# Attention probabilities turned in 32 by 32 blocks by VectorE, and value products as 32-row strips

## The chip, the cores and the metric

The kernel runs on one core of a Trainium2 chip. The metric is the device time of one execution in microseconds (us); lower is better. Five engines work side by side, each through its own list of instructions in order: TensorE (PE in the profile; its weight loads are PEld), VectorE (DVE), ScalarE (ACT), GpSimd (POOL) and SyncE (SP), which here only issues DMAs. They wait for one another through semaphores.

## The reference

Two layers (256 tokens, width 1024, float32). Each layer is a half SwiGLU block, a mixer with three branches, and a second half SwiGLU block. Only the mixer's attention is touched:

```python
# per layer: h = rms_norm(x); one projection h @ w_in, split into q, k, v and gates of the branches
# A: sparse attention over the top 64 of 256 keys, 8 heads, one shared key and value
s = jnp.einsum('bqhd,bqkd->bhqk', qb, kg)
p = masked_softmax(s, (sel <= t[None, :, None])[:, None])
return jnp.einsum('bhqk,bqkd->bqhd', p.astype(vg.dtype), vg)
# C: compressed, selected and sliding-window attention, 8 heads in 2 key groups, each softmax(q k) v
o = gb[..., 0:1] * o_c + gb[..., 1:2] * o_s + gb[..., 2:3] * o_w
# B: pooling over windows of 2, 4, 8 and 16 tokens, then a small product per group
merged = g_a * (y_a @ proj_a[l]) + g_b * (y_b @ proj_b[l]) + g_c * (y_c @ proj_c[l])
x = x + merged @ w_out[l]
```

## The kernel before

All weights stream from HBM in units of 128x2048 floats through a ring of three buffers (`raw`). A float32 product is made of three faster ones: ACT rounds a unit to `whi` (L513, two parts), DVE subtracts to get the rest `wlo` (L856, two parts), and PE multiplies hi by hi, lo by hi and hi by lo into a bank `G` (L1260 to L1262). A unit is rounded when PE has released the buffer three units earlier, and PE's product waits for DVE's subtraction.

The mixer takes 33 units. Its input projection runs as chunks of 512 columns for each of two token blocks; a chunk is 24 products. The twelve last chunks, `for k in range(12)`, bring the merge gates, which need only a tanh, and the attention is threaded between them. I call them **steps 0 to 11**. The attention is cut into 14 **batches** (`BATCHES`): for query block 0, selected and window attention with two head groups each (batches 0 to 3; 128 keys, 4 heads, a tile of 128x512) and compressed attention (batch 4; 15 keys, 8 heads); the same for query block 1 (batches 5 to 8 with 256 keys, a tile of 128x1024, and batch 9); and sparse attention (10 and 11 with 128 keys, 12 and 13 with 256). Each batch passes through every engine:

- PE `batch_scores`: scores into banks `SC0` and `SC1`, which all batches share, so scores of batch b+1 wait until DVE has read batch b (`s_drained`).
- DVE `mask_and_max` (L1058 to L1066): mask, row maximum, and so `sm` out of `SC`.
- ACT `exps` (L668): exponentials into `probs`, with row sums.
- DVE `weigh` (L1075 to L1085): one over the sum, times the gate, times `probs`.
- PE `batch_turn` (L1431): transposes of `probs` in 128x128 blocks into banks `T0` and `T1`; ACT `drain_probs` (L644) copies them to `pT`.
- PE `batch_values` (L1492, L1481): `pT` times the values into bank `O0` or `O1`.

The lists are written by hand. In step k PE does chunk, values of batch k-1, turn of batch k, scores of batch k+2. DVE does `weigh(k+1)`, `mask_and_max(k+2)` and, up to step 7, `topk_round()` (the search for the 64 best keys); ACT drains the chunk and does `exps(k+2)`. In odd steps both engines also have one weight unit at the start and one at the end (`split`), so there is one unit between any two batches. After step 11 come six products with the branches' own projections (`project`), each needing DVE's `gated` of an earlier one, then the transposes of the merged result (`turn_mg`).

Of the kernel before, what the change touches and what calls it, by code (L numbers as in the profile page):

```python
# [24 lines left out]
F32 = mybir.dt.float32  # L25
# [6 lines left out]
P = 128  # L32
# [17 lines left out]
RING = 3  # L50
# [14 lines left out]
C_IQ, C_KVC, C_KVS, C_KVW, C_QN, C_QD, C_U = 220, 476, 732, 988, 1244, 1756, 2268  # L65
# [13 lines left out]
K_CB, K_CMPB, K_VALID, K_BAND = (KC_FIRST + o for o in (0, 256, 288, 290))  # L79
# [12 lines left out]
BANK_END = {("nsa", 0): 5, ("nsa", 1): 10, ("dsa", 0): 12, ("dsa", 1): 14}  # L92
# [13 lines left out]
def turns_of(b):  # L106

    kind, qt, _ = BATCHES[b]
    if kind == "cmp":
        return [[(h, 0) for h in range(grp, 8, 2)] for grp in range(2)]  # L110
    return [[(h, kb) for h in (0, 2, 1, 3)] for kb in range(qt + 1)]


def turn_names(b):
    return [f"p{b}_{j}" for j in range(len(turns_of(b)))]


def turn_order():

    names = ["ckv", "kv", "ik", "iq", "kd", "kvc", "ksw", "qn0", "qn1", "hid", "qd0", "qd1", "gelt", "cmpo"]  # L120
    extra = {0: ["band0"], 1: ["band1"], 2: ["yb0"], 3: ["yb1"]}
    for k in range(12):
        names += turn_names(k) + extra.get(k, [])
    names += turn_names(12) + turn_names(13) + ["mg0", "mg1", "mg2", "mg3"]
    return names


TURNS = turn_order()
TURN_AT = {n: i for i, n in enumerate(TURNS)}
PER_BANK = [len(TURNS[0::2]), len(TURNS[1::2])]  # L130


def trunk(nc, x_in, pos_in, stream, small_in, w1_in, const_in, final_in, out):
    ctx = ExitStack()
    with ctx:
# [47 lines left out]
        probs = [sb("probs0", [P, 1024]), sb("probs1", [P, 1024])]  # L183
        pT = sb("pT", [P, 8, P])
# [21 lines left out]
        vc = ikd[:, 0, :, :]  # L206
# [8 lines left out]
        T = [bank("T0"), bank("T1")]  # L215
        SC = [bank("SC0"), bank("SC1")]
        O = [bank("O0"), bank("O1")]
# [31 lines left out]
        t_drained = [sem("t_drained0"), sem("t_drained1")]  # L249
# [8 lines left out]
        weighed = sem("weighed")  # L258
# [38 lines left out]
        def wait_drained(eng, l, *names, opening=None):  # L297


            last = [0, 0]  # L300
            for i in map(TURN_AT.get, names):
                last[i % 2] = max(last[i % 2], i // 2 + 1)
            if opening is not None:
                i = TURN_AT[opening]
                last[i % 2] = max(last[i % 2], i // 2)
            for b in range(2):
                if last[b]:
                    eng.wait_ge(t_drained[b], l * PER_BANK[b] + last[b])

        def turn_bank(name):  # L310
            return T[TURN_AT[name] % 2]

        def mark_drained(ins, name):
            ins.then_inc(t_drained[TURN_AT[name] % 2], 1)

# [38 lines left out]

        LIFT_GAIN = [W_G1, W_GM, W_G2]
# [7 lines left out]
        def _(sp):  # L363
# [14 lines left out]
            with sp.Fori(1, n_units // RING) as r:  # L378
                for j in range(RING):

                    sp.wait_ge(hi_done, r * RING * PARTS + (j + 1) * PARTS)
                    sp.wait_ge(lo_done, r * RING * PARTS + (j + 1) * PARTS)
                    load_unit(j, bass.ds(r * RING + j, 1))
# [16 lines left out]
        def _(pool):  # L400
# [63 lines left out]
            for l in range(L):  # L464
# [38 lines left out]
                pool.wait_ge(gz_drained, l * 24 + 10)  # L503
# [6 lines left out]
        def _(act):  # L510
# [34 lines left out]
            def square(v, tok):  # L545

                if tok:

                    act.wait_ge(x_up, (v + 1) * 4)
                    act.wait_ge(squares_done, v * 2 + 1)  # L550
                act.activation(
                    probs[0][:, :], x[:, tok, :], ACT.Square, accum_out=ss[:, tok : tok + 1]
                ).then_inc(squares_done, 1)
# [69 lines left out]
            def mixer(l):  # L623
# [36 lines left out]
                def exps(b):  # L660
                    n, nh = keys_of(b), heads_of(b)
                    w = 16 if n == N_CMP else n
                    act.wait_ge(negmax_done, l * NB + b + 1)
                    if b >= 2:

                        act.wait_ge(t_filled, filled(l, turn_names(b - 2)[-1]))
                    for hh in range(nh):
                        ins = act.activation(  # L668
                            probs[b % 2][:, hh * w : hh * w + n], sm[:, hh * w : hh * w + n], ACT.Exp,
# [3 lines left out]

                def drain_probs(b):
                    if b:

                        act.wait_ge(values_done, l * NB + b)
                    rows = N_CMP if BATCHES[b][0] == "cmp" else P
                    for j, name in enumerate(turn_names(b)):
                        n = len(turns_of(b)[j])  # L680
                        drain(
                            name, pT[0:rows, 4 * j : 4 * j + n, :].rearrange("p b q -> p (b q)"),
                            turn_bank(name)[0:rows, 0 : n * P],
                        )
# [13 lines left out]
                def split_o(branch, tok, dst, ks):  # L698

                    act.wait_ge(values_done, l * NB + BANK_END[branch, tok])  # L700
                    act.activation(
                        dst[:, ks : ks + 4, tok * P : (tok + 1) * P],
                        O[tok][:, :].rearrange("p (k t) -> p k t", k=4), ACT.Copy,
                    ).then_inc(t_hi_done, 1)
# [5 lines left out]
                for tok in range(TOKS):  # L710
                    if tok:
                        act.wait_ge(kv_squares, l * 2 + 1)
                    act.activation(
                        probs[0][:, 0:P], z[:, tok, C_CKV : C_CKV + P], ACT.Square, accum_out=sskv[:, tok : tok + 1]
# [40 lines left out]
                for j in range(2):  # L755
                    drain(
                        f"qd{j}", qdT[:, 2 * j : 2 * j + 2, :].rearrange("p a t -> p (a t)"),
                        turn_bank(f"qd{j}")[:, :],
                    )
                drain("gelt", gelT.rearrange("p y n -> p (y n)"), turn_bank("gelt")[:, 0 : 2 * ROWS])  # L760
# [4 lines left out]
                act.activation(kcT[:, 0:N_CMP], turn_bank("cmpo")[:, 0:N_CMP], ACT.Copy, scale=0.5)  # L765
                drain(
                    "cmpo", vc[0:N_CMP, :, :].rearrange("p g d -> p (g d)"), turn_bank("cmpo")[0:N_CMP, 64:192],
                    scale=0.5,
                )
                exps(1)  # L770
                split(l, at, 13)
                for k in range(12):
# [3 lines left out]
                    drain_gate(c, tok)  # L776
                    if k in (5, 10):
                        split_o("nsa", k // 10, ychi, 0)
                    drain_probs(k)
                    if k + LEAD < NB:  # L780
                        exps(k + LEAD)
                    if k < 2:
                        drain(
                            f"band{k}", pooledT[:, 2 * k : 2 * k + 2, :].rearrange("p g t -> p (g t)"),
                            turn_bank(f"band{k}")[:, :],
                        )
                    elif k < 4:
                        name = f"yb{k - 2}"
                        act.wait_ge(t_filled, filled(l, name))
                        for g in range(2):  # L790
                            gg = 2 * (k - 2) + g
                            ins = act.activation(
                                ybhi[:, gg, :], turn_bank(name)[:, g * S : (g + 1) * S], ACT.Copy,
                                scale=small[:, W_PSC + gg : W_PSC + gg + 1],
                            )
                        ins.then_inc(t_hi_done, 1)
# [3 lines left out]
                drain_probs(12)  # L800
                split(l, at, 26)
                drain_probs(13)
# [988 lines left out]
```

## Time and profile before

| | us |
|---|---|
| median of 3 runs (1225.08 to 1225.47) | 1225.21 |
| profiled execution | 1226.32 |
| its span in the trace | 1224.5 |
| PE busy | 1205.6 (98%) |
| DVE busy | 955.8 (78%) |
| ACT busy | 640.2 (52%) |

The profiled execution is 1.1 us above the median and 1.8 us longer than the span. Times in the trace count from the span's start. The mixer of the first layer lies at about 196 to 436 us and that of the second at 796 to 1036; the rows below are from the first.

### The profile page before, as it was taken

Reading aid. Unit: us, or ns where it says so; the run is one execution under the profiler, and the core shown is the slowest. Engines: PE = TensorE matmul, PEld = TensorE weight load, DVE = VectorE, ACT = ScalarE, POOL = GpSimd, SP = SyncE. Lnnn points to the kernel's source line nnn. Section 1 sums busy time; section 2 is a strip of 40 time slices with the busy share of each in tenths; the row PEclk is TensorE's granted clock in tenths of the full one; section 3 lists DMA queues with packets and bytes.
Section 4 is the critical chain, followed back from the end, with each engine's and each line's share of the span. In section 5 each row is a group of like instructions: output and inputs, shape, how many; then the busy total and the mean of one; then the engine's idle time right before and its main releaser. Section 6 shows DMA issues by size and latency. Waiting matters only on the chain.

```text
span 1224.5 us, 17782 instructions
## 1 busy us (share of the span) xinstructions
PE 1205.6 (98%) x5856; PEld 978.8 (80%) x5856; DVE 955.8 (78%) x2096; ACT 640.2 (52%) x1079; POOL 70.0 (6%) x151
## 2 busy tenths in 40 slices
PE   7999999999999999999999999999999999999996
PEld 6888888887777888888888888888877778888885
DVE  5988886657767788898798888765667686988886
ACT  5444446656765464444464444465666735444442
POOL 4300000420000000000000000024000000000000
PEclk8999999999999999999999999999999999999998
DMA  8655554543233545555555555544433354555553
GB/s 315 244 180 193 206 180 163 198 155 134 108 138 138 184 170 210 194 185 203 206 210 203 206 185 192 206 172 151 151 120 123 119 187 158 194 200 204 206 189 136
DMA packets 31587, 220.84 MB, mean 180 GB/s; under 512 B 3504, under 2 KB 4144, under 8 KB 5552
## 3 DMA queue, kind: packets, MB, share of 16 engines
q1 hardware_dynamic: 30384, 214.60, 49.0%
q10 hardware_dynamic: 1120, 5.57, 1.3%
q8 instruction: 31, 0.51, 0.2%
q14 instruction: 20, 0.16, 0.0%
q0 software_dynamic: 32, 0.00, 0.0%
HBM read 218.58 MB, written 1.05 MB: 179 GB/s over the span
## 4 chain that ended last, share of the span: by engine, by line
PE 97%; DVE 1%; DMA 1%; ACT 0%; issue 0%; ACTq 0%; SPq 0%; DVEq 0%
PE G L1260 23%; PE G L1262 23%; PE G L1261 23%; PE O L1262 3%; PE O L1260 3%; PE O L1261 3%; PE SC L1262 3%; PE SC L1261 3%; PE SC L1260 3%; PE T L1431 3%; PE SC L1441 2%; PE O L1492 2%; PE T L1276 1%; DVE wlo L856 1%; DMA raw<-stream 1%; ACT whi L513 0%
## 5 line engine op out<-in xcount | busy, mean ns | idle before, releaser
L856 DVE TENSOR_TENSOR wlo<-raw,whi 128x1024 fp32r<-128x1024 f32 x398 | 471.7, 1227 | 176.3 <-ACT whi L513 174.6
L513 ACT ACTIVATE whi<-raw 128x1024 fp32r<-128x1024 f32 x398 | 399.0, 1053 | 245.3 <-PE G L1262 120.4
L1260 PE MATMUL G<-whi,xhi 128*128 128x512 f32 x1184 | 464.4, 392 | 4.1 <-DVE xlo L880 4.1
L1262 PE MATMUL G<-whi,xlo 128*128 128x512 f32 x1184 | 458.5, 387 | 0.0
L1261 PE MATMUL G<-wlo,xhi 128*128 128x512 f32 x1184 | 458.4, 387 | 0.0
L1260 PEld LDWEIGHTS G<-whi,xhi 128*128 128x128 f32 x1184 | 223.0, 188 | 53.1 <-DVE wlo L856 4.3
L1262 PEld LDWEIGHTS G<-whi,xlo 128*128 128x128 f32 x1184 | 223.0, 188 | 45.7
L1261 PEld LDWEIGHTS G<-wlo,xhi 128*128 128x128 f32 x1184 | 223.2, 188 | 43.7
L937 DVE STREAM_TRANSPOSE shared_q<-shared_q 32x128 f32<-32x128 f32 x640 | 193.6, 303 | 8.3
L571 ACT ACTIVATE shared_q<-G,stat 128x256 f32<-128x256 f32 x88 | 41.8, 476 | 79.4 <-PE G L1262 75.7
L668 ACT ACTIVATE probs<-sm,stat 128x256 f32<-128x256 f32 (+2 forms) x128 | 51.9, 407 | 53.6 <-DVE stat L1066 53.6
L1260 PE MATMUL O<-whi,ybhi 128*128 128x512 f32 x176 | 69.1, 393 | 0.0
L1262 PE MATMUL O<-whi,yblo 128*128 128x512 f32 x176 | 68.5, 389 | 0.0
L1262 PE MATMUL SC<-whi,yblo 128*128 128x512 f32 x176 | 68.5, 389 | 0.0
L1260 PE MATMUL SC<-whi,ybhi 128*128 128x512 f32 x176 | 68.5, 389 | 0.0
L1261 PE MATMUL SC<-wlo,ybhi 128*128 128x512 f32 x176 | 68.5, 389 | 0.0
L1261 PE MATMUL O<-wlo,ybhi 128*128 128x512 f32 x176 | 68.5, 389 | 0.0
L577 ACT ACTIVATE ybhi<-shared_q 128x512 fp32r<-128x512 f32 x40 | 25.3, 633 | 74.0 <-DVE shared_q L937 74.0
L417 POOL TENSOR_TENSOR rot<-z,trig 128x64 f32<-128x64 f32 (+3 forms) x14 | 8.0, 572 | 763.4 <-ACT z L631 763.1
L926 DVE SCALAR_TENSOR_TENSOR shared_q<-shared_q,stat,G 128x256 f32<-128x256 f32 x88 | 42.3, 481 | 3.1
L1262 PEld LDWEIGHTS O<-whi,yblo 128*128 128x128 f32 x176 | 33.0, 188 | 6.9
L1261 PEld LDWEIGHTS SC<-wlo,ybhi 128*128 128x128 f32 x176 | 33.0, 188 | 6.9
(173 smaller groups left out, 990.4 us busy)
## 6 DMA issues: line engine op xcount, KB each, us to landing
raw<-stream SPq DMA_DIRECT2D x201, 1024.0 KB, 4.8
gates<-w_in ACTq DMA_DIRECT2D x2, 2048.0 KB, 8.7
x<-x_in SPq DMA_DIRECT2D x2, 512.0 KB, 7.5
out<-x SPq DMA_DIRECT2D x4, 256.0 KB, 2.0
small<-small_in ACTq DMA_DIRECT2D x2, 414.5 KB, 3.3
const<-const_in SPq DMA_DIRECT2D x1, 689.0 KB, 14.7
z<-final_in SPq DMA_DIRECT2D x1, 512.0 KB, 3.6
kvcT<-kvcT ACTq DMA_DIRECT2D x2, 255.0 KB, 3.6
```

The costliest lines, as they stand in the source:

```text
L513: act.activation(whi[s][:, c : c + PART], raw[s][:, c : c + PART], ACT.Copy).then_inc(hi_done, 1)
L571: act.activation(tg[:, tok, :], G[tok][:, 0:FCH], ACT.Tanh, scale=rs_half[:, tok : tok + 1]).then_inc(tanh_done, 1)
L577: act.activation(hThi[j].rearrange("p k t -> p (k t)"), turned, ACT.Copy).then_inc(ht_hi_done, 1)
L668: ins = act.activation(probs[b % 2][:, hh * w : hh * w + n], sm[:, hh * w : hh * w + n], ACT.Exp, scale=0.125, bias=negmax[:, hh : hh + 1] ...
L856: dve.tensor_tensor(wlo[s][:, c], raw[s][:, c], whi[s][:, c].bitcast(F32), ALU.subtract).then_inc(lo_done, 1)
L926: dve.scalar_tensor_tensor(h[:, tok, :], h[:, tok, :], rs_sq[:, tok : tok + 1], G[tok][:, FCH : 2 * FCH], ALU.mult, ALU.mult).then_inc(h_d ...
L937: ins = dve.transpose(turned[32 * c : 32 * c + 32, :, :, r, :], blocks[32 * r : 32 * r + 32, :, :, c, :])
L1260: pe.matmul(o, ahi, bhi, start=first, stop=False)
L1261: pe.matmul(o, ahi, blo, start=False, stop=False)
L1262: return pe.matmul(o, alo, bhi, start=False, stop=last)
L1431: ins = pe.transpose(t[0:rows, n * P : (n + 1) * P], src, ident)
L1441: ins = pe.matmul(SC[half][:, j * n : (j + 1) * n], qT[rows, pr, qt * P : (qt + 1) * P], kT_[rows, 0:n], start=True, stop=True)
```

## The change

The probabilities are no longer transposed by PE. After `weigh` DVE transposes the tile in place, in blocks of 32x32 (`dve.transpose`, L1125 of the changed kernel). Block (a, kk) then holds, on the 32 partitions of strip a, 32 keys against the 32 queries of strip a. The value product is made of strips: for each 32 keys kk and each strip a (those above the diagonal left out), a product with 32 rows, 64 columns of values and 128 moving columns (two batches with two heads each). Its values must lie on the strip's partitions, so SP copies each 32 rows of values to four places (`spread_nsa`, `spread_dsa`). The four strips accumulate in four banks (`TO`, which takes the place of `T0`, `T1`, `O0` and `O1`). So two batches share one run of strip products (`VALUE_GROUPS`: groups of 20, 20, 8, 52, 52, 8, 20 and 52 products, 232 for a layer), and the result of a group of batches must be drained (`o_drained`) before the next begins, as there is one set of sums now.

Around it, some work moves. The pooling products (`band`, `yb`) go from steps 0 to 3 to before and after the last chunk ahead of the steps; the turn of the sparse branch's queries (`qd`) goes from there into step 0; three of the eight `topk_round()` go from steps 5 to 7 to earlier places. The compressed values are masked by DVE into `own_v`.

```diff
+VALUE_GROUPS = [(0, 1), (2, 3), (4,), (5, 6), (7, 8), (9,), (10, 11), (12, 13)]
+VALUES_AT = {1: 0, 3: 1, 4: 2, 6: 3, 8: 4, 9: 5, 11: 6}
+        TO = ctx.enter_context(nc.psum_tensor("TO", [P, 4, 512], F32))
+        T, O = [TO[:, 0, :], TO[:, 1, :]], [TO[:, 2, :], TO[:, 3, :]]
...
@@ SP
+            def spread_nsa(c):
+                for a in range(STRIPS):
+                    sp.dma_start(nsa_v[c][strips(a), :, :], z[strips(c), :, C_V : C_V + 256]).then_inc(nsa_v_in, 16)
+            def spread_dsa(c):
+                for a in range(STRIPS):
+                    sp.dma_start(dsa_v[strips(a), :, c, :], zkv[strips(c), :, HD:P]).then_inc(dsa_v_in, 16)
...
@@ ACT, exps(b)
-                        act.wait_ge(t_filled, filled(l, turn_names(b - 2)[-1]))
+                        act.wait_ge(turned_probs, l * NB + b - 1)
...
@@ ACT, the last chunk ahead of the steps
+                exps(1)
+                for j in range(2):
+                    for g in range(2):
+                        ins = act.activation(
+                            ybhi[:, gg, :], turn_bank(f"yb{j}")[:, g * S : (g + 1) * S], ACT.Copy,
...
                 split(l, at, 13)
                 for k in range(12):
                     drain_gate(c, tok)
-                    drain_probs(k)
                     if k + LEAD < NB:
                         exps(k + LEAD)
-                    if k < 2:
-                        drain(f"band{k}", ...
-                    elif k < 4:
-                        name = f"yb{k - 2}"
...
@@ DVE, weigh(b)
-                    dve.tensor_tensor(p, p, f.unsqueeze(2).to_broadcast([P, nh, n]), ALU.mult).then_inc(weighed, 1)
+                    then(dve.tensor_tensor(p, p, f.unsqueeze(2).to_broadcast([P, nh, n]), ALU.mult))
+                    dve.transpose(turned[:, 0 : nh * w], own[:, 0 : nh * w]).then_inc(turned_probs, 1)
...
@@ PE, in place of batch_turn and batch_values
+                def strip_values(n):
+                    group = VALUE_GROUPS[n]
+                    kind, qt, _ = BATCHES[group[0]]
+                    pe.wait_ge(turned_probs, l * NB + group[-1] + 1)
+                    opens = {0: 0, 3: 1, 6: 2, 7: 3}
+                    if opens.get(n):
+                        pe.wait_ge(o_drained, l * 4 + opens[n])
+                    for kk in range(1 if kind == "cmp" else 4 * (qt + 1)):
+                        for a in range(max(0, kk - 4 * qt), STRIPS):
+                            for grp in range(2):
...
+                                ins = pe.matmul(
+                                    TO[grp * HD : (grp + 1) * HD, a, 0:P], v, p, start=n in opens and kk == 0, stop=True,
+                                    skip_group_check=True)
...
                 for k in range(12):
                     chunk(c, tok)
-                    if k:
-                        batch_values(k - 1)
-                    batch_turn(k)
+                    if k in VALUES_AT:
+                        strip_values(VALUES_AT[k])
                     if k + LEAD < NB:
                         batch_scores(k + LEAD)
```

First place: DVE's list in steps 4 and 5, from the end of a weight unit over `weigh` of a 256-key batch to the start of the next `mask_and_max`. Before:

```order
L856 TENSOR_TENSOR wlo<-raw,whi 128x1024 [waits hi_done] x2
L1075 RECIPROCAL fac<-stat 128x4 [waits exp_done]
L1083 TENSOR_TENSOR fac<-fac,sig 128x4 [waits dve_step]
L1085 TENSOR_TENSOR probs<-probs,fac 128x1024 [waits dve_step]
L1058 MEMSET stat 128x1 [waits exp_done,s_filled]
```

In the changed kernel:

```order
L893 TENSOR_TENSOR wlo<-raw,whi 128x1024 [waits hi_done]
L1112 RECIPROCAL fac<-stat 128x4 [waits exp_done]
L1120 TENSOR_TENSOR fac<-fac,sig 128x4 [waits dve_step]
L1124 TENSOR_TENSOR probs<-probs,fac 128x1024 [waits dve_step]
L1125 STREAM_TRANSPOSE probs<-probs 128x1024 [waits dve_step]
L1095 MEMSET stat 128x1 [waits exp_done,s_filled]
```

One instruction is added, between the weighing of one batch and the masking of the next, and it waits for the multiplication's end.

Second place: PE's list at the end of step 6, after the chunk's last product (`G`): values of batch 5, turn of batch 6, scores of batch 8. Before:

```order
L1492 MATMUL O<-pT,z 64x256 [waits t_drained1,t_drained0]
L1492 MATMUL O<-pT,z 64x256 x3
L1431 MATMUL T<-const,probs 128x128 [waits t_drained0,weighed]
L1431 MATMUL T<-const,probs 128x128 x3
L1431 MATMUL T<-const,probs 128x128 [waits t_drained1]
L1431 MATMUL T<-const,probs 128x128 x3
L1441 MATMUL SC<-kswT,shared_q 128x256 [waits s_drained]
L1441 MATMUL SC<-kswT,shared_q 128x256 x3
```

In the changed kernel, at the same place:

```order
L1534 MATMUL TO<-probs,z 64x128 [waits o_drained,turned_probs]
L1534 MATMUL TO<-probs,z 64x128 x51
L1487 MATMUL SC<-kswT,shared_q 128x256 [waits s_drained]
L1487 MATMUL SC<-kswT,shared_q 128x256 x3
```

The transposes are gone, and 52 strip products for batches 5 and 6 stand where step 6 and step 7 had values of one batch each; step 7 has none. The scores keep their place and their wait for DVE.

## Rows read from the trace of the kernel before

**Rows 1.** The page: the chain that ended last, by engine.

```profile
PE 97%; DVE 1%; DMA 1%; ACT 0%; issue 0%; ACTq 0%; SPq 0%; DVEq 0%
```

**Rows 2.** DVE and ACT in time, steps 5 and 6: start, length, [idle before <- releaser].

```profile
321.87 0.42 DVE L1060 CUSTOM_DVE_ANT_0 sm<-SC,const 128x256 f32<-128x256 f32 x1
...
326.70 2.36 DVE L856 TENSOR_TENSOR wlo<-raw,whi 128x1024 fp32r<-128x1024 f32 x2 [1.86 <-ACT whi L513]
...
330.53 0.42 DVE L1060 CUSTOM_DVE_ANT_0 sm<-SC,const 128x256 f32<-128x256 f32 x1
...
339.19 0.17 DVE L1060 CUSTOM_DVE_ANT_0 sm<-SC,const 128x15 f32<-128x15 f32 x1
...
323.57 0.51 ACT L668 ACTIVATE probs<-sm,stat 128x256 f32<-128x256 f32 x1 [2.74 <-DVE stat L1066]
...
325.55 1.99 ACT L513 ACTIVATE whi<-raw 128x1024 fp32r<-128x1024 f32 x2
```

**Rows 3.** The chain that ended last: start, length, PE pieces between chunks.

```profile
294.47 1.06 PE T L1598 x4
...
301.00 0.58 PE O L1492 x4
301.58 0.59 PE T L1431 x4
...
326.81 1.01 PE O L1492 x8
327.83 1.02 PE T L1431 x8
328.85 1.06 PE SC L1441 x8
...
335.62 1.01 PE O L1492 x8
```

**Rows 4.** All waits, longest in total first: us, times, longest.

```profile
DVE sm L1060 <- issue: 7.5, 10, 1.3
```

**Rows 5.** One line's instructions, step 6 and the hidden-layer product: count, ns, first and last start.

```profile
L1492 PEld LDWEIGHTS O<-pT,z x4: 132/134/136, 326.7 to 326.8; 128*64 128x64 f32 x4
...
L1544 PE MATMUL T<-gates,sm x64: 272/273/297, 254.3 to 256.0; 128*32 128x128 f32 x64
```

**Rows 6.** Groups by line and form: busy us, mean ns.

```profile
L937 DVE STREAM_TRANSPOSE shared_q<-shared_q 32x128 f32<-32x128 f32 x640 | 193.6, 303 | 8.3
...
L1085 DVE TENSOR_TENSOR probs<-probs,fac 128x1024 f32<-128x1024 f32 x12 | 14.7, 1225 | 0.4
```

**Rows 7.** Timeline, the way into the steps: DVE, then ACT, then PE.

```profile
263.51 0.29 DVE L1060 CUSTOM_DVE_ANT_0 sm<-SC,const 128x128 f32<-128x128 f32 x1 [1.34 <-issue]
...
271.07 0.28 DVE L1060 CUSTOM_DVE_ANT_0 sm<-SC,const 128x128 f32<-128x128 f32 x1
...
278.16 0.28 DVE L1060 CUSTOM_DVE_ANT_0 sm<-SC,const 128x128 f32<-128x128 f32 x1
...
288.53 0.59 ACT L644 ACTIVATE kvcT<-T 128x512 f32<-128x512 f32 x1
...
297.94 0.81 ACT L792 ACTIVATE ybhi<-T,small 128x256 fp32r<-128x256 f32 x2
...
269.78 0.71 PE L1441 MATMUL SC<-kswT,shared_q 64*128 64x128 f32 x8
```

**Rows 8.** Timeline, the way out of the steps: DVE, then PE.

```profile
372.12 0.42 DVE L1060 CUSTOM_DVE_ANT_0 sm<-SC,work 128x256 f32<-128x256 f32 x1
...
384.16 1.40 DVE L1111 SCALAR_TENSOR_TENSOR gates<-gates,G 128x512 f32<-128x512 f32 x2
...
385.25 1.09 PE L1431 MATMUL T<-const,probs 128*128 128x128 f32 x8
```

**Rows 9.** PE at the start of the run, and two stretches with PEclk, the granted clock.

```profile
13.76 0.77 PE L1260 MATMUL G<-whi,xhi 128*128 128x512 f32 x1 [4.12 <-DVE xlo L880]
...
13.70:19.30 5.60, 5.54 (x14) 4.31 (x15) 4.76 (x14) 4.22 (x8) 3.80 (x9) 0.50 0.91 356
```

More of the change, by code:

```diff
@@ L103, in heads_of, with slot_of @@
     return 8 if BATCHES[b][0] == "cmp" else 4
[L106 to L128, printed above, removed]
-TURN_AT = {n: i for i, n in enumerate(TURNS)}
-PER_BANK = [len(TURNS[0::2]), len(TURNS[1::2])]
+TURN_BANK = {
+    "ckv": 0, "kv": 1, "ik": 0, "iq": 1, "kd": 0, "kvc": 1, "ksw": 0, "qn0": 1, "qn1": 0, "hid": 1, "band0": 2, "band1": 3,
+    "gelt": 0, "yb0": 2, "yb1": 3, "cmpo": 1, "qd0": 0, "qd1": 1, "mg0": 0, "mg1": 1, "mg2": 2, "mg3": 3}
+TURNS = list(TURN_BANK)
+TURN_AT = {n: i for i, n in enumerate(TURNS)}
+TURN_NO = {n: sum(TURN_BANK[m] == TURN_BANK[n] for m in TURNS[: i + 1]) for i, n in enumerate(TURNS)}
+PER_BANK = [sum(b == k for b in TURN_BANK.values()) for k in range(4)]
+def slot_of(b):
+    kind, qt, g = BATCHES[b]
+    pair = next(n for n, group in enumerate(x for x in VALUE_GROUPS if len(x) == 2) if b in group)
+    return 2 * (pair % 2) + g
 def trunk(nc, x_in, pos_in, stream, small_in, w1_in, const_in, final_in, out):
@@ L248, in trunk @@
         t_filled = sem("t_filled")
-        t_drained = [sem("t_drained0"), sem("t_drained1")]
+        t_drained = [sem(f"t_drained{i}") for i in range(4)]
         t_hi_done = sem("t_hi_done")
@@ L698, in split_o @@
                 def split_o(branch, tok, dst, ks):
[L700 to L704, printed above, removed]
+                    act.wait_ge(values_done, l * NG + GROUP_END[branch, tok])
+                    act.activation(by_strips(dst, ks, tok), strip_sums, ACT.Copy).then_inc(t_hi_done, 1)
                 for f in range(3):
@@ L1155, in mixer @@
                 weigh(0)
+                dve.wait_ge(kc_done, l + 1)
+                own = const[:, K_OWN : K_OWN + 2].unsqueeze(2).to_broadcast([P, 2, HD])
+                mark_drained(dve.tensor_tensor(
+                    own_v, turn_bank("cmpo")[:, 64:192].rearrange("p (g d) -> p g d", g=2), own, ALU.mult), "cmpo")
                 mask_and_max(1)
+                topk_round()
+                for j in range(2):
+                    dve.wait_ge(t_hi_done, l * 10 + j + 1)
+                    for g in range(2):
+                        gg = 2 * j + g
+                        ins = dve.scalar_tensor_tensor(
+                            yblo[:, gg, :], turn_bank(f"yb{j}")[:, g * S : (g + 1) * S],
+                            small[:, W_PSC + gg : W_PSC + gg + 1], ybhi[:, gg, :].bitcast(F32),
+                            ALU.mult, ALU.subtract)
+                    mark_drained(ins, f"yb{j}")
                 split(l, at, 13)
@@ L1559, in mixer @@
                 chunk(5, 1)
+                for j in range(2):
+                    t = open_turn(f"yb{j}", f"band{j}")
+                    for g in range(2):
+                        gg = 2 * j + g
+                        ins = pe.matmul(
+                            t[:, g * S : (g + 1) * S], small[:, W_POOL + gg * P : W_POOL + (gg + 1) * P],
+                            pooledT[:, gg, :], start=True, stop=True)
+                    ins.then_inc(t_filled, 1)
                 t = open_turn("cmpo", "gelt")
@@ L1734, in _constants @@
         c[:, K_VALID + qt] = ok.any(axis=1)
+    for grp in range(2):
+        c[:, K_OWN + grp] = np.where(r // CMP_W % 2 == grp, 0.5, 0.0)
     for g, w in enumerate(WINDOWS):
```

273 lines of the change are left out of this document (134 added, 139 removed).

## Prediction

> **What bounds the kernel now.** The page puts 97% of the chain that ended last on PE [rows 1]: read alone, it says that work taken off PE comes back as time. That view names one chain. In the steps there is a second one of nearly the same length, and it shows when the timelines of DVE and ACT are read side by side [rows 2]. The reader is to follow one batch there, number 7. DVE starts to mask it at 321.87. ACT starts its exponentials at 323.57, having waited 2.74 for that ("<-DVE stat"). ACT rounds the next weight unit at 325.55, straight after. DVE starts to subtract that unit at 326.70, having waited 1.86 for it ("<-ACT whi"). Then come DVE's subtraction and weighing, 3.83 together, and at 330.53 it masks batch 8. The round closes without a word from PE: 1.70 + 1.98 + 1.15 + 3.83 = 8.66 us, and again 8.66 from 330.53 to 339.19. PE's step in the same place is 8.81 (values of one step to values of the next, 326.81 to 335.62 [rows 3]). So each of the two engines waits in every round though neither looks full on the page, and the round has 0.15 us to spare against PE.
>
> PE can't run away from the round: scores of batch b+1 need the banks that masking of batch b frees, so its lead is less than one step.
>
> **The change, part by part.**
>
> *PE, all three mixers' work of one layer.* Values go: 6 pieces of 0.58 and 8 of about 1.01. Turns go: 6 of 0.59, 8 of about 1.02 [rows 3]. Together 23.2 us. Strips come: 232 products. Their nearest row is the hidden-layer product [rows 5]: 32 products, two records each, on the four column quarters of the array, start within 1.7 us, so 0.053 each. Strips can use eight places (four row strips, two column halves); that four weight loads for the two column halves start within 0.1 us [rows 5] shows that parts of the array work at once. Eight at once would be 0.027, one alone 0.21 (four times the row). I take 0.053: 12.3 us, and 0.15 to start each of 8 groups (4 records take 0.58 and 8 take 1.01, so 0.43 for four and 0.15 of start), 1.2. PE loses 23.2 - 13.5 = 9.7 us of work in a layer (15.8 with 0.027).
>
> *The round.* Between weighing and masking stands now a transpose that waits for the weighing. No row has one of 128x1024. The one there is moves 128 elements of a partition in 303 ns; a two-input operation over the very tile takes 1225 [rows 6]. Below, it could cost no more than the row, 0.30; above, eight such rows, 2.42. I take the same pace as the operation on the same tile, 1.25 with its wait; on the line from 303 to 1225, a 128x512 then costs 0.70, a compressed batch 0.30. I take it since the 303 is what a fixed start of some 0.17 and one element at that pace give (1225 - 303 over 896 elements is 1.03 ns each).
>
> The Trainium skill (Vector Engine (DVE) Microarchitecture Reference, section 3.8) says that the reorder array in front of the engine sustains one element per cycle and lane when it transposes. By it a 1024-wide one would cost about 1.1 us beside its start, and the sum below would stay within 1 us a layer; the row of 303 fits it, no row here shows the wide one.
>
> So a 256-key round becomes 8.66 + 1.25 = 9.9 us, while PE's step falls to about 7.7 (8.81 - 2.03, and half of 52 x 0.053 in the mean, less than 0.15 of starts). DVE and ACT become the bound, and PE waits in its scores.
>
> *The way into the steps.* Two pairs of pooling products, 1.06 each less a shared start, now precede the scores of batch 1 on PE: those ended at 270.49 and end at about 272.5. Masking of batch 1 moves from 271.07 to 272.5 (+1.4) [rows 3, 7]. Then ACT has the four `ybhi` (two take 0.81, a follower starts 0.1 earlier: 1.4) before it rounds the next unit, and DVE one 0.70 transpose. Masking of batch 2 moves from 278.16 [rows 7] by 3.5, to 281.7.
>
> *The rounds of batches 2 to 12* took 372.12 - 278.16 = 94.0 us [rows 7, 8]. Added: transposes 5 x 1.25 + 4 x 0.70 + 2 x 0.30 = 9.65. Taken away: ACT's pooling drains, which stood between exponentials and rounding, two `kvcT` of 0.59 and two pairs of `ybhi` of 0.81, less 0.1 of overlap each, 2.4 [rows 7]; and DVE's waits for scores: 7.5 us in 10 times over both layers [rows 4], 3.75 in each, of which 1.34 fall to batch 0, ahead of these rounds [rows 7], so 2.4. Net +4.9. Masking of batch 13 moves by 3.5 + 4.9 = 8.4, to 380.5.
>
> *The way out.* From there the same engines carry on: exponentials, rounding, subtraction, `gated`, weighing of batch 13 with another 1.25, draining of the sums, another unit, `gated`. That last began at 384.16 and frees the second branch's projection after its first half, at 384.85; it now does at 384.85 + 8.4 + 1.25 = 394.5. PE began that projection at 386.3, after its last turns [rows 8]: +8.2. Behind it the values of batch 13 (1.0) no longer stand between projections: +7.2. From there to the end of the layer nothing is changed, and no slack is left to win it back (PE and DVE alternate there).
>
> *Hidden at no cost.* The 32 copies of values on SP's queue in a layer lie ahead of loads of units that are wanted a round or more later; three `topk_round` that move fill DVE's waits for rounding, both where they were (1.86 [rows 2]) and where they go. ACT loses its copies of turned probabilities, which lay in its 2.74 of waiting [rows 2]: no gain. If copies should hold up a load, whole rounds would slip; nothing in the rows asks for that.
>
> **The sum.** +7.2 in each of two layers: +14.4. On the profiled execution's 1226.3 that gives 1240.7, a span of 1238.9; the median lies 1.1 lower, 1225.2, so **1239.6 us**. Under 0.2% (2.5 us) a measurement of this kernel can't tell from no change.
>
> **Rivals.**
>
> *PE remains the bound.* The page's reading: 9.7 to 15.8 us a layer come back, 1194 to 1206 us. For it: 97% of the chain. Against it: two rounds in succession of 8.66 in which neither engine waits for PE. It needs a round that doesn't grow, and since PE's step would be 7.7, one that shrinks by a ninth. 0.08.
>
> *Flat transposes.* At 0.30 whatever the width, the 13 on the path (11.6 us as I take them) cost 3.9, and +7.2 turns into -0.5 a layer: 1224. A 128x1024 transpose of about 0.35 us decides the sign; cheaper ones (two elements at once) end faster than before by a few us. 0.15 for all that ends below 1233.
>
> *Dear transposes.* At eight rows for a wide one (2.42, and 1.2 for 512) they add 6 x 1.17 + 5 x 0.5 = 9.5 a layer: 1258. Nothing in the 303 rules it out. 0.10.
>
> *The clock falls.* At the run's start PE had waited 4.12 us, and its next products ran at a granted clock of 0.50, the 1.2 GHz level, 14 records in 5.6 us [rows 9], 0.4 each where the 24 products of a step's chunk take 5.7 us (329.91 to 335.62 [rows 3]), 0.24 each. PE's new waits are some 3 us long, around steps 5 and 7 and before the second half of the first projection. In the steps the round covers a slow chunk. In the projection 24 products cost up to 5 us more, some of it in the wait: +2 to +5 a layer, 1244 to 1250, more with dear transposes. The Trainium skill (TensorE: Matmul & The Clock Gate, Part 1) calls the low level the default that activity lifts, which goes with these rows. 0.13.
>
> *Strips that don't overlap.* At 0.21 each, 49 us a layer: PE gains 27 of work, 1279. Rows 5 speak against it. 0.04.
>
> **How the numbers follow.** The forecast, 1233 to 1250 without a fallen clock: 0.50. The range of 8 in 10 leaves out the PE rival, the strips and the outer parts of the two on transposes: 1226 to 1258, from nearly flat transposes to eight rows for one. Faster by over 0.2%: the PE rival 0.08 and a third of the flat case, 0.13. Same: 0.05, the rest of it near 0.30. Slower: 0.82.
>
> **What would show it.** On the page: busy PE falls by 20 us or more while the span grows; the chain gets long shares of DVE and ACT lines. A 128x1024 transpose at 1.2 us, 128x512 at 0.7. Masking of batches 6, 7 and 8 about 9.9 us apart, without idle time before it; PE idle before scores and before the first projection's second half; strips of 52 in 1.5 to 2.9 us. I am wrong if maskings lie under 8.7 apart, if PE has no idle time in steps 4 to 11, or if the merge's first transposes come less than 5 us later in the layer than before.

## The result and the profile after

The changed kernel takes 1241.43 us (median of 4 runs, 1239.44 to 1241.93), the one before on the same chip 1225.27: ratio 1.0126, 95% interval 1.0114 to 1.0138. It is slower by 16.2 us, 8.1 in each of two layers. Forecast were 1239.6 and 7.2 a layer.

The page of the changed kernel: busy time of PE and DVE, the granted clock in 40 slices, and the chain that ended last by engine.

```profile
PE 1192.0 (96%) x6448; PEld 975.5 (79%) x6448; DVE 980.0 (79%) x2127; ACT 614.9 (50%) x1037; POOL 73.1 (6%) x151
...
PEclk9999999999899999999999999999999999999998
...
PE 77%; DVE 13%; ACT 6%; issue 3%; DMA 1%; ACTq 0%; DVEq 0%; SPq 0%
```

[rows 1] had PE 97%. A fifth of the chain now belongs to DVE and ACT, and in a slice within the first layer's steps the granted clock is under 0.9 (the "8" in the middle of the line PEclk; the kernel before has an 8 in its first and its last slice only).

The timeline of the changed kernel in steps 4 to 7, DVE, then ACT, then PE; it answers to [rows 2, 3].

```profile
313.56 0.42 DVE L1097 CUSTOM_DVE_ANT_0 sm<-SC,const 128x256 f32<-128x256 f32 x1
...
322.33 1.25 DVE L1125 STREAM_TRANSPOSE probs<-probs 128x1024 f32<-128x1024 f32 x1
323.50 0.65 DVE L1130 TENSOR_TENSOR yclo<-TO,ychi 128x512 fp32r<-128x512 f32 x1
324.08 0.42 DVE L1097 CUSTOM_DVE_ANT_0 sm<-SC,const 128x256 f32<-128x256 f32 x1
...
328.84 2.36 DVE L893 TENSOR_TENSOR wlo<-raw,whi 128x1024 fp32r<-128x1024 f32 x2 [3.09 <-ACT whi L559]
...
332.78 1.25 DVE L1125 STREAM_TRANSPOSE probs<-probs 128x1024 f32<-128x1024 f32 x1
333.96 0.42 DVE L1097 CUSTOM_DVE_ANT_0 sm<-SC,const 128x256 f32<-128x256 f32 x1
...
325.79 0.51 ACT L720 ACTIVATE probs<-sm,stat 128x256 f32<-128x256 f32 x1 [5.50 <-DVE stat L1103]
...
327.77 1.99 ACT L559 ACTIVATE whi<-raw 128x1024 fp32r<-128x1024 f32 x2
...
315.08 1.13 PE L1487 MATMUL SC<-kswT,shared_q 64*128 64x256 f32 x8 [2.80 <-DVE stat L1097]
316.14 0.64 PE L1306 MATMUL G<-whi,xhi 128*128 128x512 f32 x1
...
324.30 2.08 PE L1534 MATMUL TO<-probs,z 32*64 32x128 f32 x104 [0.84 <-DVE yclo L1130]
```

The reader follows batch 7 once more. DVE masks it at 324.08, right behind what stands ahead of it. ACT takes it 1.71 later, having waited 5.50, and rounds a unit at 327.77. DVE subtracts from 328.84, weighs, transposes at 332.78, and masks batch 8 at 333.96: 9.88 us (8.66 before), without idle time ahead of a mask. PE stands still for 2.80 us ahead of the scores of batch 7 (315.08), and for 0.84 ahead of the strips of batches 5 and 6 (324.30); in the kernel before it is idle for 0.13 us in the whole mixer (196 to 436). Masks 5 to 8 are 9.95, 10.52 and 9.88 apart; 9.9, 10.5 and 9.9 would be the round with a 1.25 transpose and, in the middle one, the draining of sums (0.65).

To set the two kernels side by side, an operation far ahead of the edits is needed, since the start of a run varies: ACT's drain of one chunk, at 254.43 before and at 251.41 after. Before, with PE's first transposes of the merge, and the first mask of the second layer:

```profile
254.43 0.69 ACT L631 ACTIVATE z<-G,stat 128x512 f32<-128x512 f32 x1 [0.65 <-PE G L1262]
...
406.52 1.03 PE L1431 MATMUL T<-const,gates 128*128 128x128 f32 x8
...
863.20 0.28 DVE L1060 CUSTOM_DVE_ANT_0 sm<-SC,const 128x128 f32<-128x128 f32 x1 [1.34 <-issue]
```

After, with the masks of batches 0, 1, 2 and 13 between:

```profile
251.41 0.69 ACT L677 ACTIVATE z<-G,stat 128x512 f32<-128x512 f32 x1 [0.65 <-PE G L1308]
...
261.49 0.29 DVE L1097 CUSTOM_DVE_ANT_0 sm<-SC,const 128x128 f32<-128x128 f32 x1 [2.50 <-issue]
...
270.60 0.29 DVE L1097 CUSTOM_DVE_ANT_0 sm<-SC,const 128x128 f32<-128x128 f32 x1
...
279.89 0.29 DVE L1097 CUSTOM_DVE_ANT_0 sm<-SC,const 128x128 f32<-128x128 f32 x1
...
378.29 0.42 DVE L1097 CUSTOM_DVE_ANT_0 sm<-SC,work 128x256 f32<-128x256 f32 x1
...
411.55 1.03 PE L1477 MATMUL TO<-const,gates 128*128 128x128 f32 x8
...
869.26 0.28 DVE L1097 CUSTOM_DVE_ANT_0 sm<-SC,const 128x128 f32<-128x128 f32 x1 [2.50 <-issue]
```

Counted from that drain, with before from [rows 7, 8]:

| | before | after | later by | predicted |
|---|---|---|---|---|
| mask of batch 0 | 9.08 | 10.08 | 1.00 | not spoken of |
| mask of batch 1 | 16.64 | 19.19 | 2.55 | 1.4 |
| mask of batch 2 | 23.73 | 28.48 | 4.75 | 3.5 |
| mask of batch 13 | 117.69 | 126.88 | 9.19 | 8.4 |
| merge's first transposes | 152.09 | 160.14 | 8.05 | 7.2 |
| mask 0 to mask 0 of the next layer | 599.69 | 607.77 | 8.08 | 7.2 |

So 4.75 us arise on the way in, 4.44 in the rounds of batches 2 to 12, and 1.14 are given back on the way out.

The groups of the changed kernel for the transposes (line, form, count, busy us, mean ns):

```profile
L1125 DVE STREAM_TRANSPOSE probs<-probs 128x1024 f32<-128x1024 f32 x12 | 14.9, 1246 | 0.4
...
L1125 DVE STREAM_TRANSPOSE probs<-probs 128x512 f32<-128x512 f32 x12 | 8.5, 712 | 0.4
...
L1125 DVE STREAM_TRANSPOSE ikd<-cmp_probs 128x128 f32<-128x128 f32 x4 | 1.2, 311 | 0.1
```

The three disputed prices are 1.25, 0.71 and 0.31, where 1.25, 0.70 and 0.30 were taken.

### The profile page after: what moved, and what is told of

Read it like the earlier page. It is cut to its first block, busy times and chain, and to the rows that moved or that the text cites. A ratio compares the mean times of both kernels' runs of the same rounds, so it can differ in the third digit from the quotient of the medians.

```text
span 1237.7 us, 18921 instructions
## 1 busy us (share of the span) xinstructions
PE 1192.0 (96%) x6448; PEld 975.5 (79%) x6448; DVE 980.0 (79%) x2127; ACT 614.9 (50%) x1037; POOL 73.1 (6%) x151
## 4 chain that ended last, share of the span: by engine, by line
PE 77%; DVE 13%; ACT 6%; issue 3%; DMA 1%; ACTq 0%; DVEq 0%; SPq 0%
PE G L1306 19%; PE G L1308 18%; PE G L1307 18%; DVE wlo L893 6%; PE TO L1308 3%; PE TO L1306 3%; PE TO L1307 3%; PE SC L1308 3%; PE SC L1307 3%; PE SC L1306 3%; ACT probs L720 3%; ACT whi L559 2%; DVE probs L1124 2%; DVE sm L1097 2%; PE TO L1322 1%
## 5 line engine op out<-in xcount | busy, mean ns | idle before, releaser
L720 ACT ACTIVATE probs<-sm,stat 128x128 f32<-128x128 f32 (+1 forms) x96 | 42.5, 444 | 91.1 <-DVE stat L1103 91.1
L1306 PE MATMUL TO<-whi,ybhi 128*128 128x512 f32 x176 | 69.1, 393 | 0.0
L1308 PE MATMUL TO<-whi,yblo 128*128 128x512 f32 x176 | 68.5, 389 | 0.0
L1307 PE MATMUL TO<-wlo,ybhi 128*128 128x512 f32 x176 | 68.5, 389 | 0.0
L1308 PEld LDWEIGHTS TO<-whi,yblo 128*128 128x128 f32 x176 | 33.1, 188 | 6.9
```

The costliest lines, as they stand in the source:

```text
L720: ins = act.activation(p[:, hh * w : hh * w + n], sm[:, hh * w : hh * w + n], ACT.Exp, scale=0.125, bias=negmax[:, hh : hh + 1], accum_out ...
L1306: pe.matmul(o, ahi, bhi, start=first, stop=False)
L1307: pe.matmul(o, ahi, blo, start=False, stop=False)
L1308: return pe.matmul(o, alo, bhi, start=False, stop=last)
```

## The experiments

The round theory is the prediction's: mask, exponentials, rounding, subtraction, weighing and, new, the transpose close a loop between DVE and ACT, and this loop sets the steps. Its rival is that PE's chain (strips, starts, a fallen clock) costs the time. The spacing of masks tells them apart beside the totals. All times are medians; the kernel before gave 1225.2 to 1225.4 beside each set.

| run | us | masks 2 to 3 | masks 7 to 8 | masks 2 to 13 |
|---|---|---|---|---|
| before | 1225.3 | 7.65 | 8.66 | 94.0 |
| changed | 1241.4 | 7.92 | 9.88 | 98.4 |
| changed, no wide transposes | 1220.9 | 7.17 | 8.59 | 89.0 |
| changed, two transposes | 1266.1 | 8.66 | 11.15 | 107.8 |
| changed, few strips | 1242.1 | 7.92 | 9.88 | 98.4 |
| before with transposes added | 1242.5 | 8.40 | 9.94 | 100.9 |
| changed, weigh first | 1219.4 | 6.93 | 8.88 | 87.7 |
| before, weigh first | 1225.6 | 7.56 | 8.77 | 93.4 |
| changed, reordered | 1201.6 | 6.94 | 6.68 | 81.3 |
| before, reordered | 1225.4 | 7.57 | 8.77 | 93.4 |
| reordered, few strips | 1203.3 | 6.94 | 6.68 | 81.2 |
| reordered, no wide transposes | 1199.3 | 6.23 | 7.16 | 79.8 |

In the reordered kernel short and long rounds alternate (6.68 and then 8.89); there the last column is the one to compare.

**The wide transposes left out.**

```diff
-                    then(dve.tensor_tensor(p, p, f.unsqueeze(2).to_broadcast([P, nh, n]), ALU.mult))
-                    dve.transpose(turned[:, 0 : nh * w], own[:, 0 : nh * w]).then_inc(turned_probs, 1)
+                    ins = dve.tensor_tensor(p, p, f.unsqueeze(2).to_broadcast([P, nh, n]), ALU.mult)
+                    if kind == "cmp":
+                        then(ins)
+                        ins = dve.transpose(turned[:, 0 : nh * w], own[:, 0 : nh * w])
+                    ins.then_inc(turned_probs, 1)
```

> The changed kernel without its twelve wide transposes a layer; the values' products then read the probabilities as they lie, so the branch outputs are not the reference's, with as many products as before. Round theory (DVE and ACT set the steps): each 256-key round falls from 9.9 to about 8.7 us, each 128-key round by 0.7, so masks of batches 6, 7, 8 start 8.7 us apart; 6 x 1.25 + 6 x 0.71 = 11.7 us a layer go, of which at most 1 stays with PE where it becomes the bound: 1241.4 - 22 = 1219, between 1216 and 1223. PE theory (PE's own chain, the strips or the fallen clock cost the time): 1239 to 1242.

1220.94 us, ratio to before 0.9959 (0.9945 to 0.9974); masks 7 and 8 are 8.59 apart. 20.5 of the 23.4 us that the transposes last come back: they lie on the path.

**The wide transposes done twice.**

```diff
+                    if kind != "cmp":
+                        then(dve.transpose(turned[:, 0 : nh * w], own[:, 0 : nh * w]))
                     dve.transpose(turned[:, 0 : nh * w], own[:, 0 : nh * w]).then_inc(turned_probs, 1)
```

> The changed kernel with each wide transpose done twice in place, the second behind the first; the second turns the probabilities back, so the branch outputs are not the reference's. Round theory: 11.7 us more a layer, all of it on the path, so 1241.4 + 23.4 = 1265, between 1262 and 1270; masks of batches 6, 7, 8 start 11.1 us apart. If DVE still had room in the steps: under 1250.

1266.12 us, ratio 1.0337 (1.0320 to 1.0354): +24.7 for another 23.5 of transposes. DVE, busy for 79% of the span, has no room here.

**Most strips left out.**

```diff
-                    for kk in range(1 if kind == "cmp" else 4 * (qt + 1)):
+                    for kk in range(1):
```

> The changed kernel with only the first eight strip products of each group of batches (64 of 232 in a layer), so the branch outputs are not the reference's. By the trace 52 products take 2.1 us, so PE loses about 6.7 us of work in a layer. Round theory: PE only waits longer for the masks; the strips of the last group (52 to 8, 1.7 us) lie on the way out, where DVE's gates are waited for anyway: 1241.4 less at most 2, 1239 to 1242. PE theory: 13 us less, 1228.

1242.13 us, ratio 1.0136 (1.0119 to 1.0153); the masks lie as in the changed kernel. PE does less and waits longer. The PE theory wanted 1228.

**The transposes alone, in the kernel before.**

```diff
-                    dve.tensor_tensor(p, p, f.unsqueeze(2).to_broadcast([P, nh, n]), ALU.mult).then_inc(weighed, 1)
+                    then(dve.tensor_tensor(p, p, f.unsqueeze(2).to_broadcast([P, nh, n]), ALU.mult))
+                    dve.transpose(spare[:, 0 : nh * w], probs[b % 2][:, 0 : nh * w]).then_inc(weighed, 1)
```

> The kernel before, with one thing added: behind each weighing DVE also transposes the weighed probabilities into a spare tile that nobody reads; PE's turns follow that transpose. PE's work is as before. Round theory: 256-key rounds go from 8.66 to 9.9 us, above PE's step of 8.8; 9.65 us of transposes in the rounds and 1.25 with batch 13, less the waits of DVE for scores (2.4) and what was slack: 7 to 9 us a layer, 1225.3 + 16 = 1241, between 1238 and 1245. PE theory: DVE has room beside PE, 1225 to 1228.

1242.54 us, ratio 1.0145 (1.0128 to 1.0162), rounds of 9.94. So the transposes alone cost what the whole change costs, though PE has all its old work here: in the changed kernel the lighter PE and the moved work together bring about 1 us. The two sums are alike, but not their parts. From mask 0 to mask 2 this run takes 16.2 us and the changed kernel 18.4 (14.7 before), from mask 2 to mask 13 they take 100.9 and 98.4 (94.0 before): the change also moves pooling work out of the rounds and onto the way in.

**One order changed: DVE weighs ahead of the subtraction.** In `after` and, with the same lines, in `before`.

```diff
                 for k in range(12):
-                    if tok:
-                        split(l, at, 2 * c + 2)
                     weigh(k + 1)
+                    if k:
+                        split(l, at, 13 + k)
...
-                    if tok and k < 11:
-                        split(l, at, 2 * c + 3)
```

> The changed kernel with one order changed on DVE: in the steps the weighing and transpose of a batch stand ahead of the subtraction of the weight unit, not behind it. No work is added or left out. Round theory: ACT's rounding of the unit (1.15 us) now runs beside weighing and transpose and leaves the round: mask 1.5 + exponentials 2.0 + weighing and transpose 2.8 + subtraction 2.3 = 8.7 us instead of 9.9 for 256 keys, 6.9 instead of 7.9 for 128 keys; 11 rounds x 1.0 to 1.15 = 10 to 12 us a layer: 1241.4 - 21 = 1220, between 1214 and 1226. If what counts is DVE's amount of work or PE's chain: 1239 to 1242.

> The kernel before with the same order changed on DVE (weighing ahead of the subtraction of the unit). Its PE stands idle for only 0.1 us in the whole mixer, its step is 8.8 us, its round 8.66. Round theory: the round falls to 7.5 us, PE's step stays the bound, nothing comes of it: 1223 to 1226. If DVE's order were worth something by itself (as it would be if it saved work or queueing there): 10 us or more less, as in the changed kernel.

The changed kernel falls to 1219.40 us, ratio 0.9946 (0.9929 to 0.9962); the kernel before stays at 1225.59, ratio 0.9999 (0.9990 to 1.0009). No instruction is added or dropped, so it isn't DVE's amount of work that counts, but what stands in the loop: ACT's rounding left it, and the round went from 9.88 to 8.88. The timeline of DVE in this run, the round from batch 7 to batch 8:

```profile
321.12 0.42 DVE L1097 CUSTOM_DVE_ANT_0 sm<-SC,const 128x256 f32<-128x256 f32 x1
...
324.92 0.18 DVE L1112 RECIPROCAL fac<-stat 128x4 f32<-128x4 f32 x1 [2.14 <-ACT probs L720]
326.59 1.25 DVE L1125 STREAM_TRANSPOSE probs<-probs 128x1024 f32<-128x1024 f32 x1
327.76 2.32 DVE L893 TENSOR_TENSOR wlo<-raw,whi 128x1024 fp32r<-128x1024 f32 x2
330.00 0.42 DVE L1097 CUSTOM_DVE_ANT_0 sm<-SC,const 128x256 f32<-128x256 f32 x1
```

The subtraction has no wait in front of it any more; the one that is left, 2.14 for the exponentials, replaces 3.09 for exponentials and rounding. In the kernel before the round doesn't fall to the 7.5 us that the loop alone would take: it stays at 8.77, since PE's step holds it.

**Two orders changed.** For odd batches ACT also rounds ahead of the exponentials. (In `before`, the same two edits.)

```diff
@@ DVE
-                    if tok:
-                        split(l, at, 2 * c + 2)
                     weigh(k + 1)
+                    if tok:
+                        split(l, at, 2 * c + 2)
@@ ACT
+                    if tok:
+                        split(l, at, 2 * c + 3)
                     if k + LEAD < NB:
                         exps(k + LEAD)
-                    if tok:
-                        split(l, at, 2 * c + 3)
```

> The changed kernel with two orders changed in the steps. For even batches DVE weighs and transposes ahead of the subtraction of the unit. For odd batches, whose unit PE has released before their scores, ACT rounds that unit ahead of the exponentials, so that DVE subtracts it while ACT takes the exponentials. No work is added or left out. Round theory: even rounds 8.7 us (256 keys), odd rounds 1.5 + 2.3 + 2.8 = 6.6; two rounds take 15.3, no more than PE's two steps (2 x 7.7), so PE becomes the bound and its 14 us of idle time in a layer's steps and way out mostly go: 1241.4 - 28 = 1213, between 1206 and 1220, below the kernel before. PE theory: 1239 to 1242.

> The kernel before with the same two orders changed as in the reordered changed kernel. Nothing is left out. PE theory of the kernel before (its PE is idle for 0.1 us in the mixer): nothing comes of it, 1224 to 1227, so that the gain of the reordered changed kernel is that of the change itself. If the reordering were worth something alone: 1210 or less.

The changed kernel with these orders takes 1201.58 us, ratio to before 0.9800 (0.9784 to 0.9816): faster than both kernels. The expectation (1206 to 1220) counted PE's idle time alone; products at the low clock had lengthened its busy time, and that goes too: with the same products PE is busy for 1180.2 us instead of 1192.0. The kernel before with them: 1225.41, ratio 1.0001 (0.9991 to 1.0010). Three stretches of a layer, the changed kernel (PE's busy time first, the granted clock third from the end):

```profile
310.00:340.00 30.00, 24.01 (x204) 18.55 (x203) 21.52 (x56) 13.91 (x34) 0.00 (x0) 0.89 0.30 106
340.00:374.00 34.00, 31.13 (x292) 23.56 (x291) 21.58 (x75) 17.50 (x53) 0.00 (x0) 1.00 0.35 125
374.00:394.00 20.00, 14.63 (x149) 10.95 (x148) 17.17 (x28) 9.81 (x18) 0.00 (x0) 0.91 0.35 116
```

and the reordered one:

```profile
310.00:340.00 30.00, 29.51 (x339) 22.84 (x338) 26.12 (x82) 19.03 (x53) 0.00 (x0) 1.00 0.37 132
340.00:374.00 34.00, 34.00 (x304) 26.82 (x303) 28.52 (x70) 21.58 (x49) 0.00 (x0) 1.00 0.42 152
374.00:394.00 20.00, 19.90 (x92) 16.15 (x89) 18.21 (x23) 6.87 (x8) 0.00 (x0) 1.00 0.60 210
```

PE is full again: 14.2 us idle in these 84 us become 0.6. The change does free PE; its gain had gone into waits for DVE. The time is the one that the rival "PE remains the bound" gave (1194 to 1206): it lacked only a round short enough.

**What bounds the reordered kernel.** The edits for few strips and for no transposes, made on it.

> The reordered changed kernel (ACT rounds ahead of the exponentials for odd batches, DVE weighs ahead of the subtraction for even ones) with only the first eight strip products of each group (64 of 232 in a layer), so the branch outputs are not the reference's. If PE is now the bound, the 6.7 us of strips that go in a layer come back, as far as the rounds (15.3 us for two, against PE's 14.5 then) let them: 1201.6 - 8, between 1190 and 1197. If the rounds are still the bound: 1201 to 1202, as the same edit gave nothing without the reordering.

> The reordered changed kernel without the twelve wide transposes of a layer; the values' products read the probabilities as they lie, so the branch outputs are not the reference's. If PE is now the bound, the transposes lie in DVE's waits and their removal gives nothing: 1200 to 1202, against the 20 us that it gave without the reordering. If the rounds are still the bound: 10 us or more, under 1192.

Few strips: 1203.30 us, ratio 0.9817 (0.9801 to 0.9834), no gain, where 1190 to 1197 was expected. The masks lie as in the reordered kernel, two rounds taking 15.57 us in both, and PE waits again: it is busy for 26.57 of the 30 us from 310 at a granted clock of 0.95. No transposes: 1199.32, ratio 0.9787 (0.9771 to 0.9804), 2.3 less, where nothing was expected and 20.5 had come without the reordering; 97% of its chain is PE. So calling PE the bound there was half right: loop and PE's chain are of nearly one length, as in the kernel before, and relief of either alone brings 0 to 2 us.

**The way in.** First the pooled sums behind the weight unit on ACT and DVE, then DVE's subtractions of them moved on behind the mask of batch 2.

```diff
@@ ACT, both runs
+                split(l, at, 13)
                 for j in range(2):
...
-                split(l, at, 13)
@@ DVE, first run
+                split(l, at, 13)
                 for j in range(2):
                     dve.wait_ge(t_hi_done, l * 10 + j + 1)
...
-                split(l, at, 13)
@@ DVE, second run: that loop in step 0
                         mask_and_max(k + LEAD)
+                    if k == 0:
+                        for j in range(2):
...
```

> The changed kernel with the four roundings of the pooled sums on ACT, and the four subtractions on DVE, moved behind the weight unit that follows them on the way into the steps. No work is added or left out. Round theory (what is late on the way in is late at the end of the layer): DVE gets that unit 1.4 us earlier, its subtraction then covers ACT's four roundings, batch 2 is masked 1.2 to 1.4 us earlier and so is all behind it: 1241.4 - 2.6 = 1238.8, between 1237.5 and 1240. If the steps had slack to take up a late start: 1241 to 1242.

> As the run with the pooled sums behind the weight unit, and DVE's four subtractions of the pooled sums (1.65 us) moved on once more, behind the mask of batch 2, where DVE waits 1.43 us for ACT's rounding in the changed kernel. No work is added or left out. Round theory (a late start is carried to the end of the layer, and so is an early one): the round from batch 1 to batch 2 takes 7.8 us instead of 9.3, the next one 0.2 more, the rest as before: 1.25 us less a layer, 1241.4 - 2.5 = 1239.0, between 1237.8 and 1240. If the steps had slack to take up a late start: 1241 to 1242.

The first: 1241.67 us, ratio 1.0132 (1.0115 to 1.0149), no gain. What the expectation overlooked shows in DVE's list of the changed kernel:

```profile
274.24 1.66 DVE L1207 SCALAR_TENSOR_TENSOR yblo<-TO,small,ybhi 128x256 fp32r<-128x256 f32 x4 [1.20 <-ACT ybhi L815]
275.84 2.36 DVE L893 TENSOR_TENSOR wlo<-raw,whi 128x1024 fp32r<-128x1024 f32 x2
```

DVE's own four subtractions (1.66) fill the wait for the unit. With the unit first they stand bare behind it, and batch 2 is masked 9.49 after batch 1 (9.29 in the changed kernel). The second run puts them where DVE waits anyway: 7.92 to mask 2, 8.09 instead of 7.92 to mask 3, 1239.66 us, ratio 1.0116 (1.0099 to 1.0133), 1.8 us below the changed kernel where 2.5 was expected. The two sets of runs overlap (1238.23 to 1240.47 against 1239.44 to 1241.93), so the totals alone don't show so small a gain. The traces do: from mask 0 to mask 0 of the next layer this run takes 606.54 us (263.37 to 869.91), the changed kernel 607.77, so that masks that come 1.2 us earlier are still 1.2 us earlier at the layer's end.

## Why the prediction was right

**The round.** Shown by five runs. The transpose is the one addition to the loop: without it the rounds are 8.59, with two 11.15, in the kernel before with nothing else 9.94; with ACT's rounding taken out of the loop they are 8.88, and with fewer strips they stay at 9.88. From mask 2 to mask 13 the change cost 4.44 us where +4.9 was summed. "About 9.9 apart" for batches 6, 7 and 8 left out the draining of sums between 6 and 7 (10.52), which the kernel before has there too (9.26).

**The transposes' price** (the choice that decided the sign) was 1.25 and 0.71. From 512 to 1024 elements it grows by 1.04 ns an element, from the 303 of [rows 6] 1.03 had been inferred. By the rule from the Trainium skill (Vector Engine (DVE) Microarchitecture Reference, section 3.8), one element per cycle and lane, the prediction estimated about 1.1 us for 1024 elements beside the start. The trace agrees: 1246 ns less the some 180 that the two widths leave as a start are 1.07 us.

**PE's work.** The strips take 2.08 us for 52 products, 1.13 for 20, 0.47 for 8: 10.6 us a layer, where 13.5 was taken, from 0.053 a product; 52 in 2.08 are 0.040. So PE loses 12.6 us a layer, inside the 9.7 to 15.8. PE's step of "about 7.7" was added up wrongly, since 8.81 - 2.03 + 1.38 is 8.2; with the measured 2.08 for two steps it is 7.8, so that what hung on it stands. The page's busy PE fell by 13.6 us, not by the 20 or more that was announced, because products at the low clock count longer; in the reordered kernel, without such stretches, it is 1180.2, 25.4 below the 1205.6 of before.

**The step that was mis-sized is the way in**: 4.75 instead of 3.5, 1.25 too little, of which the rounds, at 4.44 instead of 4.9, gave back 0.46. That the total missed by no more than 0.85 a layer is in this part luck: the two errors have opposite signs. Of the 1.25, 1.00 is one thing. The prediction counted the two pairs of pooling products ahead of the scores of batch 1 (now 1.8 us of PE, L1616), not the two pairs that now stand ahead of those of batch 0, where the two turns of `qd` were: 2.0 us for 1.0, so mask 0 comes 1.00 later.

From mask 0 to mask 1 it is 1.55 later, where 1.4 was summed. The changed kernel, PE, then DVE, up to mask 1 at 270.60:

```profile
260.72 0.71 PE L1487 MATMUL SC<-kswT,shared_q 64*128 64x128 f32 x8
...
267.10 1.89 PE L1616 MATMUL TO<-kvcT,small 128*128 128x256 f32 x8
...
269.73 0.71 PE L1487 MATMUL SC<-kswT,shared_q 64*128 64x128 f32 x8
...
269.78 0.71 DVE L1125 STREAM_TRANSPOSE probs<-probs 128x512 f32<-128x512 f32 x1
270.42 0.25 DVE L1199 TENSOR_TENSOR ikd<-TO,const 128x128 f32<-128x128 f32 x1
```

Counted from mask 0, PE's scores end 8.95 us behind it (6.99 before), 2.0 later, as the prediction had it. DVE comes to its mask 0.16 after their end: behind the transpose of batch 0, the drain of the compressed values that it took over from ACT, and a weighing that was 0.66 slower (below). What DVE adds there is small. In the run without the wide transposes, which takes 0.64 out of DVE's list at this place, mask 1 follows mask 0 by 9.01 instead of 9.11: PE's scores stand only 0.10 us behind.

The rest of the way in was right: 2.20 from mask 1 to mask 2, summed as 2.1. The way out gave back 1.14, summed as 1.2.

**The clock.** It fell where the prediction had placed it. In the changed kernel, two of the first layer's three stretches at the low clock, behind PE's waits (same columns as above):

```profile
316.40:319.80 3.40, 3.40 (x9) 2.61 (x9) 1.55 (x3) 3.40 (x8) 0.00 (x0) 0.51 0.00 0
...
380.70:384.80 4.10, 4.10 (x11) 3.23 (x12) 1.68 (x2) 4.10 (x10) 0.00 (x0) 0.58 0.00 0
```

PE had stood still for 2.80 and for 2.69 us before, and then ran at the 1.2 GHz level. The third (336.8 to 340.2, granted 0.50) comes behind a wait of 2.36 in step 7. The price of +2 to +5 a layer on the way out did not come due, and the rows there say why (PE, then DVE):

```profile
384.84 0.40 PE L1308 MATMUL G<-whi,yblo 128*128 128x512 f32 x1
...
383.12 2.36 DVE L893 TENSOR_TENSOR wlo<-raw,whi 128x1024 fp32r<-128x1024 f32 x2 [2.56 <-ACT whi L559]
385.40 0.68 DVE L1150 SCALAR_TENSOR_TENSOR gates<-gates,G 128x512 f32<-128x512 f32 x1
```

The slowed half projection ends at 385.24; DVE, which drains it, is at its unit until 385.4. In the steps the round covers the slow chunk in the same way: behind the first of them PE still waits 0.84 us for DVE ahead of its strips.

**Hidden things** stayed hidden: at `topk_round`'s old places DVE now waits 3.09 instead of 1.86, and the copies of values held up no unit: ACT waited for the load of a weight unit once in the whole run, at its start (5.8 us, 7.7 before).

## What to carry to other kernels

A share of 97% on PE did not mean that work taken off PE comes back: a loop between two engines that are busy for 78% and 52% of the span was 0.15 us shorter than PE's step. Before work is moved from the full engine to an idle one, follow one item from its mask to the next item's mask across the engines, and see whether the move lengthens that loop. Then look at what stands in the loop only by order (here the rounding of a weight unit): with two orders changed, the same change went from 1.3% slower to 2.0% faster.

## What was not expected of the hardware

In weighing batch 0 two small operations of DVE are slower than the same ones one batch later, while POOL rotates the sparse branch's queries, which the change moved there. The changed kernel, POOL, then DVE in batch 0, then DVE in batch 1:

```profile
268.06 0.72 POOL L463 TENSOR_TENSOR rot<-z,trig 128x256 f32<-128x256 f32 x1 [19.52 <-ACT z L677]
268.75 0.46 POOL L464 TENSOR_TENSOR rot<-z,trig 128x128 f32<-128x128 f32 x1
269.16 0.90 POOL L465 TENSOR_TENSOR rot<-z,trig 128x128 f32<-128x128 f32 x1
...
268.21 0.60 DVE L1120 TENSOR_TENSOR fac<-fac,sig 128x4 f32<-128x4 f32 x1
268.84 0.91 DVE L1124 TENSOR_TENSOR probs<-probs,fac 128x512 f32<-128x512 f32 x1
...
278.33 0.16 DVE L1120 TENSOR_TENSOR fac<-fac,sig 128x4 f32<-128x4 f32 x1
278.52 0.69 DVE L1124 TENSOR_TENSOR probs<-probs,fac 128x512 f32<-128x512 f32 x1
```

DVE's four columns take 0.60 instead of 0.16 and end when POOL's first operation ends; DVE's next takes 0.91 instead of 0.69; POOL's third takes 0.90 where its equal takes 0.46. The same 0.60 and 0.91 stand in the second layer. The Trainium skill (SBUF — State Buffer, Who interferes with whom) says that a DVE instruction with two SBUF inputs contends with a GpSimd instruction that reads SBUF, and that the port pair which the two share is an exclusive lock. These rows agree. No run moved POOL's rotation alone, so the cause is argued, not shown. The 0.66 us are DVE's alone: since PE's scores stand 0.10 us behind, the path through the layer gets at most that much longer by them.
